# Two full tiles and nine seven-product pairs per layer in the feed-forward input, difference inputs in another order

### What does this kernel compute?

```python
def swiglu(h, w_in, w_out):
    gate, up = split_cols(h @ w_in, (D_FF, D_FF))
    return (jax.nn.silu(gate) * up) @ w_out
...
for i in range(DEPTH):                       # DEPTH = 2
    ...                                      # token mixer
    h = ada_modulate(rms_norm(x, g_ffn[i]), sh2, sc2)
    x = x + gt2[:, None, :] * swiglu(h, w_ffn_in[i], w_ffn_out[i])
```

### Which lines change?

Per layer one full tile becomes a pair (3 + 8 to 2 + 9 in the first half; the second half keeps 11 pairs). VectorE makes the difference inputs in the order T0, T1, T3, T2 instead of T0, T2, T1, T3. It makes the first pair's S1 and S2 sums before T2, and the low part of S1, the last full tile's gating, S3, the low part of T2 and S4 behind T2. ScalarE and GpSimd follow the new order; GpSimd may begin the low part of T0 once T1 is made, and that of T1 once T3 is made. The slots of the weight ring are skipped at other pairs.

```diff
-FULL = 3
+FULL = 2
...
-            at += n in ((2, 3, 5, 6), (2, 4, 6))[h % 2]
+            at += n in ((3, 6), (2, 4, 6))[h % 2]
...
-                    pe.wait_ge(th_done, 4 * layer + {W_S1: 1, W_S3: 2, W_S2: 3, W_A22: 4}[i])
+                    pe.wait_ge(th_done, 4 * layer + {W_S1: 1, W_S2: 2, W_S3: 3, W_A22: 4}[i])
...
-                act.wait_ge(t_raw, 4 * layer + {0: 1, 2: 2, 1: 3, 3: 4}[j])
+                act.wait_ge(t_raw, 4 * layer + {0: 1, 1: 2, 3: 3, 2: 4}[j])
...
                 in_tile(u0, base, 0, lambda: split_hi(u0 + 2, N))
                 split_hi(u0 + 3, N)
-                for j in (0, 2, 1):
-                    t_hi(layer, j)
-                in_tile(u0, base, 1, lambda: split_hi(u0 + 4, N))
-                split_hi(u0 + 5, N)
+                t_hi(layer, 0)
+                t_hi(layer, 1)
 
                 def first_parts():
                     hi_part(n0, W_S1)
                     hi_part(n0, W_A11)
-
-                in_tile(u0, base, 2, first_parts)
-                hi_part(n0, W_S2)
+                    t_hi(layer, 2)
+                    hi_part(n0, W_S2)
+
+                in_tile(u0, base, 1, first_parts)
                 hi_part(n0, W_S3)
...
             def t_lo(layer, j):
 
-                pool.wait_ge(th_done, 4 * layer + (1 if j == 0 else 3))
-                pool.wait_ge(t_raw, 4 * layer + (3 if j == 0 else 4))
+                pool.wait_ge(th_done, 4 * layer + 1 + j)
+                pool.wait_ge(t_raw, 4 * layer + 2 + j)
...
-                for j in range(2):
-                    t_lo(layer, j)
+                t_lo(layer, 0)
+                t_lo(layer, 1)
+                lo_part(n0, W_A11)
...
-                if j == 3:
-                    dve.wait_ge(t_raw, t0 + 3)
+                if j == 3:
+                    dve.wait_ge(t_raw, t0 + 2)
...
-                def first_sums(n):
+                def first_sums(n, between=None):
 
                     dve.wait_ge(t_free, T_ADA3 if n < N_A else T_H[(0, 5, 6)[half_of(n) - 1]] + 1)
-                    for i in (W_S1, W_S2, W_S3, W_S4):
-                        s_add(n, i)
-                    lo_part(n, W_S1)
+                    s_add(n, W_S1)
+                    s_add(n, W_S2)
+                    if between is not None:
+                        between()
+                        lo_part(n, W_S1)
+                        full_gate(1)
+                    s_add(n, W_S3)
+                    if between is not None:
+                        t_lo(layer, 2)
+                    s_add(n, W_S4)
+                    if between is None:
+                        lo_part(n, W_S1)
 
                 t_part(layer, nz, 0)
                 full_gate(0, NB)
-                t_part(layer, nz, 2)
+                t_part(layer, nz, 1)
                 full_lo(0)
-                t_part(layer, nz, 1)
                 t_part(layer, nz, 3)
-                t_lo(layer, 2)
-                full_gate(1)
-                full_lo(1)
                 if layer == 1:
                     sum_mods(5)
-                first_sums(n0)
-                full_gate(2)
-                full_lo(2)
+                first_sums(n0, lambda: t_part(layer, nz, 2))
+                full_lo(1)
                 pair_stage(n0, n0 + N_A)
```

More of the change, by code:

```diff
@@ L2247, in pair_stage @@
             def pair_stage(n0, n1, u_out):
-                for i in (W_A11, W_S2, W_S3):
+                for i in (W_S2, W_S3):
                     lo_part(n0, i)
@@ L2263, in ffn_stage @@
                     split_lo(u, N)
-                for j in range(2):
-                    t_lo(layer, j)
+                t_lo(layer, 0)
+                t_lo(layer, 1)
+                lo_part(n0, W_A11)
                 pair_stage(n0, n0 + N_A, U_OUT[2 * layer])
                 out_stage(U_OUT[2 * layer], 0)
+                lo_part(n0 + N_A, W_A11)
                 pair_stage(n0 + N_A, n0 + N_ALL, U_OUT[2 * layer + 1])
@@ L2768, in t_lo @@
                 if j == 2:
-                    dve.wait_ge(th_done, 4 * layer + 2)
+                    dve.wait_ge(th_done, 4 * layer + 3)
                     V.tensor_tensor(T_lo[:, 2, :, :], T_raw[:, 2, :, :], T_hi[:, 2, :, :].bitcast(F32),
```

### What did one profiled run look like?

One profiled execution on the slowest core, in us unless ns is written; L12 is line 12 of the kernel. 1 busy time (PEld: TensorE's weight loads), 2 busy tenths in 40 slices (PEclk: granted clock), 3 DMA queues, 4 the chain that ended last, 5 costly groups with the idle time before them and its releaser, 6 DMA issues.

```text
span 1531.5 us, 29136 instructions
## 1 busy us (share of the span) xinstructions
PE 1492.0 (97%) x11405; PEld 1373.2 (90%) x11405; DVE 1069.4 (70%) x2057; ACT 634.3 (41%) x1265; POOL 580.4 (38%) x346
## 2 busy tenths in 40 slices
PE   5999999999999999999999999999999999999998
PEld 2768956899999999999888888887999999999998
DVE  1659888668887778876644444457988877688753
ACT  3434366344552145522533333334254541355423
POOL 1234841225771066722322222231227640376421
PEclk8999999999999999999999999999999999999999
DMA  9874510341344433452254444443532355333521
GB/s 335 269 264 150 141 39 2 96 114 40 104 128 159 148 83 89 116 173 67 77 167 127 127 127 127 127 128 100 171 91 56 93 168 167 86 108 83 156 79 62
DMA packets 244454, 189.21 MB, mean 124 GB/s; under 512 B 12888, under 2 KB 228608, under 8 KB 240112
## 3 DMA queue, kind: packets, MB, share of 16 engines
q1 hardware_dynamic: 231232, 178.61, 38.9%
q10 hardware_dynamic: 13104, 8.97, 1.9%
HBM read 175.44 MB, written 8.50 MB: 120 GB/s over the span
## 4 chain that ended last, share of the span: by engine, by line
PE 86%; DVE 7%; ACT 3%; issue 2%; DMA 1%; POOL 0%; ACTq 0%; SPq 0%; POOLq 0%; DVEq 0%
PE lin L860 40%; PE lin L1440 28%; PE lin L877 5%; PE S L1201 2%; PE O L995 1%; PE O L1331 1%; PE O L1254 1%; DVE acc_out L2666 1%; PE T L1234 1%; PE S L1064 1%; DMA ada_raw<-in_w_ada 1%; PE S L1120 1%; ACT act_hi L1665 1%; PE lin L1300 1%; PE T L1291 0%
## 5 line engine op out<-in xcount | busy, mean ns | idle before, releaser
L2147 POOL TENSOR_TENSOR w_lo<-w_raw,w_hi 128x1024 fp32r<-128x1024 f32 (+3 forms) x68 | 168.3, 2476 | 409.6 <-ACT w_hi L1612 409.6
L2238 POOL TENSOR_TENSOR w_lo<-ada_raw,w_hi 128x512 fp32r<-128x512 f32 x114 | 156.9, 1378 | 241.8 <-ACT w_hi L1913 241.8
L1612 ACT ACTIVATE w_hi<-w_raw 128x1024 fp32r<-128x1024 f32 (+2 forms) x110 | 125.2, 1139 | 224.7 <-PE lin L860 212.3
L860 PE MATMUL lin<-act_hi,w_hi 128*128 128x288 f32 (+1 forms) x1088 | 164.6, 302 | 5.3 <-ACT act_hi L1644 2.0
L860 PE MATMUL lin<-act_hi,w_lo 128*128 128x288 f32 (+1 forms) x1088 | 167.3, 299 | 0.2
L860 PEld LDWEIGHTS lin<-act_hi,w_hi 128*128 128x128 f32 (+1 forms) x1088 | 149.5, 189 | 15.5 <-issue 10.1
L860 PE MATMUL lin<-act_lo,w_hi 128*128 128x288 f32 (+1 forms) x1088 | 162.1, 298 | 0.0
L860 PEld LDWEIGHTS lin<-act_hi,w_lo 128*128 128x128 f32 (+1 forms) x1088 | 149.9, 188 | 7.5 <-issue 6.7
L860 PEld LDWEIGHTS lin<-act_lo,w_hi 128*128 128x128 f32 (+1 forms) x1088 | 149.6, 188 | 3.4 <-issue 2.9
L2238 POOL TENSOR_TENSOR w_lo<-s_tmp,w_hi 128x512 fp32r<-128x512 f32 x76 | 129.2, 1717 | 15.0 <-ACT w_hi L1916 15.0
L1440 PE MATMUL lin<-act_hi,w_hi 128*128 128x288 f32 x608 | 105.4, 295 | 0.0
(11 more groups left out here) (347 smaller groups left out, 3031.1 us busy)
## 6 DMA issues: line engine op xcount, KB each, us to landing
ada_raw<-in_w_ffn_in SPq DMA_DIRECT2D x76, 512.0 KB, 5.2
w_raw<-in_w_ffn_out SPq DMA_DIRECT2D x32, 704.0 KB, 4.9
ada_raw<-in_w_ada SPq DMA_DIRECT2D x20, 1024.0 KB, 7.6
ada_raw<-in_w_ada SPq DMA_DIRECT2D x32, 512.0 KB, 5.0
w_raw<-in_w_in_b SPq DMA_DIRECT2D x32, 512.0 KB, 4.2
w_raw<-in_w_in_a SPq DMA_DIRECT2D x16, 512.0 KB, 6.2
ada_qo<-in_w_ada SPq DMA_DIRECT2D x8, 1024.0 KB, 7.5
ada_raw<-in_w_ada_final SPq DMA_DIRECT2D x16, 512.0 KB, 5.6
```

Source lines behind the costliest of these rows:

```text
L860: last = nc.tensor.matmul(lin_u(u)[0:m, tok], w, (lo if p == 2 else hi)[:, at(t) if at else t, tok], start=(p == 0 and t == 0), stop=(p == ...
L1612: A(w_hi[:, u % 2, 0:n], w_raw[:, u % 2, 0:n], ACT.Copy).then_inc(whi_done, 1)
L2147: TT(w_lo[:, u % 2, 0:n], w_raw[:, u % 2, 0:n], w_hi[:, u % 2, 0:n].bitcast(F32), ALU.subtract)\
L2238: TT(ring(w_lo, q), raw, ring(w_hi, q).bitcast(F32), ALU.subtract).then_inc(ws_lo_p, 1)
```

### What were the times without the change?

| | before |
|---|---|
| median of 3 runs | 1533.2 us |
| profiled execution: own time / span | 1533.63 / 1531.5 us |
| mean granted TensorE clock | 0.992 |
| TensorE matmul busy | 1492.0 us (97%) |
| TensorE weight load busy | 1373.2 us (90%) |
| VectorE busy | 1069.4 us (70%) |
| ScalarE busy | 634.3 us (41%) |
| GpSimd busy | 580.4 us (38%) |
| chain that ended last: TensorE / VectorE / ScalarE / issue / DMA | 86 / 7 / 3 / 2 / 1% |

### What was predicted before the run?

TensorE was taken to bound the kernel where the change acts; about 5 us standing still less 1.48 us saved, 3 to 3.5 us lost per layer, 6 to 7 us in all, gave 1539 us, range 1530.5 to 1544.

### Faster or slower?

Change in run time: +0.63%.

The changed kernel took 1543.14 us (median of 4 runs, 1542.62 to 1543.74) against 1533.39 us for the kernel before, measured beside it: a ratio of 1.0063, with a 95% interval of 1.0051 to 1.0075, or 9.75 us slower. The profiled execution took 1543.48 us, with a span of 1541.7 us and a mean granted TensorE clock of 0.989.

The account below looks back on a forecast made before the run.

Parts of the forecast that it names:

- The saving: One full tile (12.80 us) traded for a pair (11.32 us) saves 1.48 us in each layer, 2.96 us in all.
- The wait on VectorE: Before the second pass of the first pair's S1, TensorE stands still about 5 us per layer while VectorE finishes its operands.
- the walk: Layer 0 times: T1 ends near 358.4, T3 363.3, S1 and S2 364.6, T2 369.7, low part of S1 370.4 us.
- The hold itself: A VectorE operation reading two SBUF tiles seems to end only after GpSimd's beside it: one sum took 3.17 us.
- The way to the other side: VectorE slips between GpSimd's operations, S1's low part is there by 365.4, about 1530.2 us; faster by over 0.2%: chance 0.10.

### Why was the prediction right in direction and short in size?

**The cause.** The changed kernel is 9.75 us slower because the first pair of each layer waits for operands that VectorE and GpSimd make late, each holding the other up. Without the third full tile TensorE reaches the first pair 12.8 us sooner, and in that time GpSimd's low parts of T0 and T1 (about 3 us each) hold VectorE's T3 and T2, and then VectorE's operations hold GpSimd's low part of S2. With those two low parts cut to 32 of 1152 columns alone the kernel took 1536.52 us instead of 1543.14; with S2's low part moved in front of VectorE's operations as well, 1532.79 us, beside 1532.52 us for the kernel before. With these two holds away, the whole measured loss is gone. The forecast was 1539 us, about 6 us of loss, by waits of this kind. That 1543.14 us still lies in its range (up to 1544) is in part luck: the stretches around the two first pairs alone lost 11.3 us, and 1.5 us came back elsewhere, where the forecast expected nothing back.

**The saving** was forecast as 1.48 us in each layer, a full tile of 12.80 us for a pair of 11.32 us. The pairs do run at that pace (the second one took 11.14 us), but the saving never shows in the time: even without the two holds (1532.79 us), small waits of the first pair used it up.

**The wait on VectorE** was forecast as about 5 us in each layer, with T3 and T2 held by GpSimd's operations. That was right. Counted from the start of the second full tile, the low part of S1 was forecast for 18.6 us later and came 18.3 us later (371.63 against 353.29). S1's second pass began 18.39 us after that start, where before it is 13.66 us with the third tile's 12.80 us taken off: 4.7 us late in layer 0, and in the same way 4.9 us in layer 1.

**The step that failed** was to end the walk at S1's low part: the forecast took 3 to 3.5 us lost in each layer, where 5.41 and 5.87 were measured. Left out was what follows S1. S2's high part stood behind T2's on ScalarE, and its low part on GpSimd began at 372.83, just as VectorE started a string of operations with two SBUF inputs each. The timeline of the changed kernel, VectorE and then GpSimd:

```profile
372.81 1.34 DVE L2771 TENSOR_TENSOR T_lo<-T_raw,T_hi 128x1152 fp32r<-128x1152 f32 x1
374.08 0.69 DVE L2795 TENSOR_TENSOR O<-ada_raw,s_tmp 128x512 f32<-128x512 f32 x1
374.69 0.74 DVE L2884 TENSOR_TENSOR hid_lo<-hf,hid_hi 128x576 fp32r<-128x576 f32 x1
375.36 0.69 DVE L2785 TENSOR_TENSOR T<-ada_raw 128x512 f32<-128x512 f32 x1
375.96 0.68 DVE L2802 TENSOR_TENSOR w_lo<-O,w_hi 128x512 fp32r<-128x512 f32 x1
```

```profile
372.83 4.37 POOL L2237 TENSOR_TENSOR w_lo<-s_tmp,w_hi 128x512 fp32r<-128x512 f32 x1 [3.56 <-ACT w_hi L1916]
```

Four VectorE operations fill 372.81 to 376.05, and GpSimd's operation, 1.3 us long when alone, ends at 377.20. From S1's second pass to S2's second pass took 5.57 us in layer 0 and 5.69 in layer 1, against 3.28 before: 2.3 and 2.4 us that the forecast lacked. (In layer 1 no wait is seen there: TensorE ran at half rate up to S2's second pass at 1164.13, and GpSimd's operation had ended at 1163.95.) With them the sum closes: 4.7 + 2.3 - 1.5 = 5.5 us in layer 0 (5.41 measured), 4.9 + 2.4 - 1.5 = 5.8 us in layer 1 (5.87).

**The hold itself**, a VectorE operation with two SBUF inputs that ends only after the GpSimd operation beside it, was read rightly from the rows of before, but for one direction only. The Trainium skill, "SBUF — State Buffer", section "SBUF: two separate sides", says that a VectorE operation with two SBUF inputs and a GpSimd operation that reads SBUF share a pair of ports by an exclusive lock, that whoever starts first has it for the whole instruction, and that the other fully blocks. The trace agrees in both directions, with one VectorE operation of T3 stretched to 2.92 us beside T_lo, and a sum with one input in PSUM untouched at 0.69 us beside another T_lo. It goes further in one point: here GpSimd lost not to one VectorE operation but to four in a row, which elsewhere in the same trace it does not (see the last section).

**The way to the other side**, VectorE slipping in between GpSimd's operations and all of the saving kept (1530.2 us), did not happen, and the run without the two holds shows why it could hardly have: even it only reaches the time of before (1532.79 us beside 1532.52).

**The fall of the clock** was not in the forecast and did not matter here. The granted clock was 0.56 on the mean of 3.9 us behind the first wait of layer 0 and 0.50 for 4.8 us in layer 1, but S2's low part was late anyway: with TensorE kept busy through the first wait, S2's second pass came at the same time (23.98 us after the second full tile instead of 23.96 in layer 0, 24.18 instead of 24.29 in layer 1), and the kernel took 1544.0 us.

**The new order** is not to blame for the trade's failure: the trade with the old order took 1545.77 us. Nor is it free: with three full tiles kept it took 1539.69 us against 1532.52. What the order would cost with T2 placed better there stays open.

### What carries over to other kernels?

When a change takes lead away from an engine off the path, walk through every operand of the next stage, not only the first one that is late, and on each engine that makes them. Where VectorE reads two SBUF tiles and GpSimd works beside it, count their operations as if they took turns, in both directions: the one that comes second loses the other's whole time, at worst that of several operations, and a row of before with a few us for a sub-microsecond operation is the sign. A tile's worth of cheaper work (1.48 us here) is soon spent on such turns.

### What did the runs show of the hardware that was not expected?

GpSimd can lose to a whole string of VectorE operations: four in a row stretched the low part of S2 from 1.3 to 4.37 us. That happened in both layers of the changed kernel and of three of its variants (low parts of T0 and T1 cut, first wait filled, three full tiles), each time when GpSimd's operation began 0.01 or 0.02 us behind the first of the four. It is not the rule. In the kernel with the low parts of T0 and T1 cut and S2's high part moved forward, GpSimd's next operation, the low part of S3, began 0.88 us into the first of the same string, got in behind it and took 1.63 us, and VectorE's next operation took 1.79 us instead of 0.69:

```profile
368.62 1.35 DVE L2771 TENSOR_TENSOR T_lo<-T_raw,T_hi 128x1152 fp32r<-128x1152 f32 x1
369.50 1.63 POOL L2237 TENSOR_TENSOR w_lo<-s_tmp,w_hi 128x512 fp32r<-128x512 f32 x1 [1.35 <-ACT w_hi L1916]
369.89 1.79 DVE L2795 TENSOR_TENSOR O<-ada_raw,s_tmp 128x512 f32<-128x512 f32 x1
```

In the later pairs, too, GpSimd gets in between two VectorE sums (at 404.79 us of the changed kernel it took 1.75 us, and VectorE's next sum 1.79). What decides between the two outcomes, these runs do not show. VectorE, against a row of GpSimd operations, got one operation through at each end: in T1, beside two weight splits of 2.41 and 2.54 us, the first two operations lasted 2.49 and 2.40 us and the six others 0.27 to 0.44.

The clock fell after pauses of different lengths, and not always. After TensorE had stood still for 2.10 us it was 0.50 in the run with the low parts of T0 and T1 cut (372.15 to 375.50) and 0.51 in the run with the first wait filled, but 1.00 after pauses of 2.09 and 2.11 us in the two layers of the run with three full tiles. The levels are full and half rate; the Trainium skill, "TensorE: Matmul & The Clock Gate", section "What's actually happening", gives them as 2.4 and 1.2 GHz. What decides between the two after a short pause, these runs do not show.
